# The first five weight chunks split by key tile, and the last addition in halves

## The edit

The first five chunks are loaded, rounded and subtracted in halves of one key tile each, with a semaphore per half and load. Their products go key tile by key tile: both token tiles with x rounded and w rounded, both with the rest of x, both with the rest of w; each group waits only for what it reads. The first piece of x is loaded and split as two key tiles, one after the other. There are 9 warm-up matmuls in place of 13. The very last addition (`fd3`, second token tile) is made in two halves of 256 columns, each with a store of its own.

```diff
-WARM = 13
+WARM = 9
+EARLY = 5
...
-    x_s = signals("x", "", each(8, "x"), each(8, "x"))
+    x_s = signals("x", "", ["x0a"] + each(8, "x"), ["x0a"] + each(8, "x"))
...
+        def load_early(d, k):
+            nc.sync.dma_start(raw[:, d, 512 * k:512 * k + 512], chunks[d][0].w[d][:, k, :]).then_inc(
+                early_landed[d][k], 16)
...
-        for d in range(NR):
+        load("x0a", X32[:, 0:1, :], dr["xT"][:, 0:1, :])
+        load_early(0, 0)
+        load("x0", X32[:, 1:2, :], dr["xT"][:, 1:2, :])
+        load_early(0, 1)
+        for d in range(1, NR):
             load_x(d)
-            load_chunk(d)
+            if d < EARLY:
+                load_early(d, 0)
+                load_early(d, 1)
+            else:
+                load_chunk(d)
...
+                    store(u.index, 1, 0, 256, 0.5)
+                    store(u.index, 1, 256, 512)
...
+        def early(d):
+
+            u, c = chunks[d]
+            h, l = whi[:, d % NH, :], wlo[:, d % NH, :]
+            ps = [product_bank(u, t) for t in range(NT)]
+            for k in range(2):
+                kt, cols = 2 * c + k, slice(512 * k, 512 * k + 512)
+                pe.wait_ge(*hi.at((d, k)))
+                for t in range(NT):
+                    te.matmul(ps[t][:], u.op.hi[:, kt, t * P:(t + 1) * P], h[:, cols], start=(kt == 0), stop=False)
+                pe.wait_ge(*u.op.ready[kt])
+                for t in range(NT):
+                    te.matmul(ps[t][:], u.op.lo[:, kt, t * P:(t + 1) * P], h[:, cols], start=False, stop=False)
+                pe.wait_ge(*lo.at((d, k)))
+                for t in range(NT):
+                    made = te.matmul(ps[t][:], u.op.hi[:, kt, t * P:(t + 1) * P], l[:, cols], start=False,
+                                     stop=(kt == u.kts - 1))
+                    if k == 1:
+                        made.then_inc(*mm.up((d, t)))
...
+        def split_early(d, k):
+            p = slice(512 * k, 512 * k + 512)
+            act.wait_ge(early_landed[d][k], 16)
+            se.activation(whi[:, d % NH, p], raw[:, d, p], ACT.Copy).then_inc(*hi.up((d, k)))
...
+        def split_early(d, k):
+            p = slice(512 * k, 512 * k + 512)
+            dve.wait_ge(*hi.at((d, k)))
+            h, l = whi[:, d % NH, p], wlo[:, d % NH, p]
+            ve.tensor_tensor(l, raw[:, d, p], h.bitcast(F32), ALU.subtract).then_inc(*lo.up((d, k)))
...
+            elif name == "fd3" and t == 1:
+                dve.wait_ge(*ended_mm(name, t))
+                for i, mark in enumerate((0.5, 1)):
+                    d = X[:, 1, 1536 + 256 * i:1792 + 256 * i]
+                    ve.tensor_tensor(d, d, ps[:, 256 * i:256 * i + 256], ALU.add).then_inc(*joined.up((name, mark)))
+                return
```

More of the change, by code:

```diff
@@ L453, in two @@
         return f"t{k // 2 * 2}"
-    xop = operand("A", 16, lambda k: x_s, lambda k: f"x{k // 2}")
+    xop = operand("A", 16, lambda k: x_s, lambda k: f"x{k // 2}" if k else "x0a")
     yc, yd = operand("Y0a", 8, lambda k: yc_s, two), operand("Y1a", 8, lambda k: yd_s, two)
@@ L587, in body, with pieces @@
                              for x in ([(d, 1)] if u.rows or u.flip else [(d, 0), (d, 1)])])
-    hi = Marks(sem("s_hi"), [(0, 0)] + [(d, 1) for d in split_of])
-    lo = Marks(sem("s_lo"), [(0, 0)] + [(d, 1) for d in split_of])
+    def pieces(d):
+        return [(d, k) for k in range(2)] if d < EARLY else [(d, 1)]
+    hi = Marks(sem("s_hi"), [x for d in split_of for x in pieces(d)])
+    lo = Marks(sem("s_lo"), [x for d in split_of for x in pieces(d)])
     OUT_ACT = dict(keep=1, silu=1, sigma=1, gate=1, mem=1, keep2=1, silu2=1, cq=1, fgate=1)
@@ L603, in body @@
     kept = Marks(sem("s_kept"), outs_of(OUT_ACT, 1))
-    joined = Marks(sem("s_joined"), outs_of(OUT_DVE, 0))
+    last = len(chunks) - 1
+    joined = Marks(sem("s_joined"), outs_of(OUT_DVE, 0)[:-1] + [("fd3", 0.5), ("fd3", 1)])
     def emptied(name, t):
@@ L613, in body @@
     raw_landed = [sem(f"s_raw{i}") for i in range(NR)]
-    first_landed = [sem(f"s_first{i}") for i in range(2)]
+    early_landed = [[sem(f"s_early{d}{k}") for k in range(2)] for d in range(EARLY)]
     landed = {}
-    for name in ([f"x{g}" for g in range(8)] + "cc rel oh pp toep b0 b1 b2 b3 conv_rows sgu_rows sgu_w pool_m pool_w x "
+    for name in (["x0a"] + [f"x{g}" for g in range(8)] + "cc rel oh pp toep b0 b1 b2 b3 conv_rows sgu_rows sgu_w pool_m pool_w x "
                  "mem memT ln_rows w2 glw glb".split()):
@@ L621, in landed_raw @@
     def landed_raw(d):
-        return raw_landed[d % NR], 16 * (d // NR + (d % NR > 0))
+        return raw_landed[d % NR], 16 * (d // NR + (d % NR >= EARLY))
     def ended_mm(name, t=1):
@@ L656, in load_chunk @@
             n = u.per * u.n
[L657 to L660, removed]
             if d >= NR and chunks[d - NR][0].rows:
@@ L704, in others, with store @@
             yield
[L706 to L709, removed]
+        def store(n, t, a=0, b=512, name=None):
+            sp.wait_ge(*joined.at((f"fd{n}", t if name is None else name)))
+            nc.sync.dma_start(out[t * P:(t + 1) * P, n * 512 + a:n * 512 + b],
+                              X[:, t, n * 512 + a:n * 512 + b]).then_inc(stored, 16)
         background = Background("sp", {"loads": others()})
@@ L742, in sync_program @@
             if u.kind == "final" and is_last(d):
-                for t in range(NT):
-                    store(u.index, t)
+                store(u.index, 0)
+                if d < last:
+                    store(u.index, 1)
+                else:
+                    store(u.index, 1, 0, 256, 0.5)
+                    store(u.index, 1, 256, 512)
             background.serve(100 * d + 14)
@@ L749, in sync_program @@
                     next_chunks()
-        nc.sync.wait_ge(stored, 16 * NT * 4)
+        nc.sync.wait_ge(stored, 16 * (NT * 4 + 1))
     def tensor_program():
@@ L1243, in product @@
             n, s = u.n, split_no[d] % NH
-            if d:
-                pe.wait_ge(*lo.at((d, 1)))
+            pe.wait_ge(*lo.at((d, 1)))
             for k in range(u.per):
@@ L1253, in product @@
                     kt, x = c * u.per + k, u.k0 + c * u.per + k
-                    if d == 0:
-                        pe.wait_ge(*lo.at((0, k)))
                     tok = slice(t * P, (t + 1) * P)
@@ L1297, in tensor_program @@
             background.catch_up(d)
-            if chunks[d][0].rows:
+            if d < EARLY:
+                early(d)
+            elif chunks[d][0].rows:
                 compressed(d)
@@ L1736, in split @@
                 act.wait_ge(*mm.at((split_of[k - NH], 1)))
[L1737 to L1741, removed]
+            if d < EARLY:
+                split_early(d, 0)
+                split_early(d, 1)
                 return
@@ L1744, in split, with split_x @@
             se.activation(whi[:, k % NH, 0:n], raw[:, d % NR, 0:n], ACT.Copy).then_inc(*hi.up((d, 1)))
[L1746 to L1749, removed]
+        def split_x(name, a, b):
+            act.wait_ge(landed[name], 16)
+            se.activation(xop.hi[:, a:b, :], X32[:, a:b, :], ACT.Copy).then_inc(*x_s["act"].up(name))
+        def split_early(d, k):
+            p = slice(512 * k, 512 * k + 512)
+            act.wait_ge(early_landed[d][k], 16)
+            se.activation(whi[:, d % NH, p], raw[:, d, p], ACT.Copy).then_inc(*hi.up((d, k)))
         def evacuate(u, t):
@@ L1789, in evacuate @@
             made.then_inc(*kept.up((name, t)))
-        for d in range(NH):
-            split_x(d)
-            split(d)
+        split_x("x0a", 0, 1)
+        split_early(0, 0)
+        split_x("x0", 1, 2)
+        split_early(0, 1)
+        for d in range(1, NH):
+            split_x(f"x{d}", 2 * d, 2 * d + 2)
+            split_early(d, 0)
+            split_early(d, 1)
         for d in range(len(chunks)):
@@ L1807, in scalar_program @@
                 if s < 8:
-                    split_x(s)
+                    split_x(f"x{s}", 2 * s, 2 * s + 2)
                 split(s)
@@ L2487, in split, with split_x @@
             n, k = u.per * u.n, split_no[d]
[L2488 to L2498, removed]
+            if d < EARLY:
+                split_early(d, 0)
+                split_early(d, 1)
+                return
+            dve.wait_ge(*hi.at((d, 1)))
+            ve.tensor_tensor(wlo[:, k % NH, 0:n], raw[:, d % NR, 0:n], whi[:, k % NH, 0:n].bitcast(F32),
+                             ALU.subtract).then_inc(*lo.up((d, 1)))
+        def split_x(name, a, b):
+            dve.wait_ge(*x_s["act"].at(name))
+            ve.scalar_tensor_tensor(out=xop.lo[:, a:b, :], in0=X32[:, a:b, :], scalar=1.0,
+                                    in1=xop.hi[:, a:b, :].bitcast(F32), op0=ALU.mult,
+                                    op1=ALU.subtract).then_inc(*x_s["dve"].up(name))
+        def split_early(d, k):
[3 more added lines that the diff above has]
+            ve.tensor_tensor(l, raw[:, d, p], h.bitcast(F32), ALU.subtract).then_inc(*lo.up((d, k)))
```

## What the kernel has to compute

```python
def first_block(x, w_in, ...):
    for l in range(DEPTH):
        h = jnp.einsum('bsd,de->bse', x, w_in[l])
        ...
        x = layer_norm(ALPHA * x + out, ln_g[l], ln_b[l])
    return x

def hybrid_layer(x, ...):
    ...
    gg, uu = jnp.split(hf @ w_gu, 2, axis=-1)
    return x + (jax.nn.silu(gg) * uu) @ w_down
```

## Baseline

| | us |
|---|---|
| median of 3 runs | 2407.92 |
| the profiled execution | 2406.64, span 2405.3 |
| TensorE (PE) busy | 2394.2 (100%) |
| VectorE (DVE) busy | 1491.2 (62%) |
| ScalarE (ACT) busy | 1122.1 (47%) |
| 16 DMA engines, mean busy share, 5 to 10 us / 10 to 20 us | 0.97 / 1.04 |
| moved, 5 to 10 us / 10 to 15 us | 309 / 415 GB/s |
| warm-up matmuls, first start to last end | 1.05 to 5.92 |
| of these, per half us, in 4.00:4.50 / 5.00:5.50 | 4 / 7 |
| from one matmul's start to the next, in the products | 0.23 |
| granted TensorE clock, 0 to 40 us | 1.00 |

### One profiled run, no edit

One profiled execution on the slowest core, in us unless ns is written; L12 is line 12 of the kernel. 1 busy time (PEld: TensorE's weight loads), 2 busy tenths in 40 slices (PEclk: granted clock), 3 DMA queues, 4 the chain that ended last, 5 costly groups with the idle time before them and its releaser, 6 DMA issues.

```text
span 2405.3 us, 28123 instructions
## 1 busy us (share of the span) xinstructions
PE 2394.2 (100%) x11324; PEld 1985.8 (83%) x11324; DVE 1491.2 (62%) x2120; ACT 1122.1 (47%) x1410; POOL 0.2 (0%) x4
## 2 busy tenths in 40 slices
PE   9999999999999999999999999999999999999999
PEld 8888888888888888888888887887888888888887
DVE  5565999865544555576667866876555555554443
ACT  5454444544443444454455555546444444443333
POOL 0000000000000000000000000000000000000000
PEclk9999999999999999999999999999999999999999
DMA  7645666666665766666544545664666666666664
GB/s 267 203 143 184 192 192 193 212 191 211 197 191 161 252 228 193 193 216 191 181 149 150 174 130 191 184 179 136 185 192 189 188 191 188 190 191 188 204 203 141
DMA packets 124942, 452.96 MB, mean 188 GB/s; under 512 B 13771, under 2 KB 15996, under 8 KB 123788
## 3 DMA queue, kind: packets, MB, share of 16 engines
q1 hardware_dynamic: 124812, 451.17, 60.4%
HBM read 448.99 MB, written 2.12 MB: 188 GB/s over the span
## 4 chain that ended last, share of the span: by engine, by line
PE 98%; DVE 1%; ACT 1%; DMA 0%; SPq 0%; issue 0%; ACTq 0%
PE ps L1257 30%; PE ps L1259 30%; PE ps L1258 30%; PE ps L774 2%; PE ps L807 1%; PE ps L788 1%; PE ps L1119 1%; DMA t_raw<-w_in 0%; PE ps L798 0%; DVE t_wlo L2491 0%; PE ps L918 0%; ACT t_whi L1744 0%; PE ps L1289 0%; PE ps L1102 0%; PE ps L1023 0%; PE ps L886 0%
## 5 line engine op out<-in xcount | busy, mean ns | idle before, releaser
L2491 DVE TENSOR_TENSOR t_wlo<-t_raw,t_whi 128x1024 fp32r<-128x1024 f32 (+1 forms) x806 | 982.7, 1222 | 800.6 <-ACT t_whi L1744 797.2
L1744 ACT ACTIVATE t_whi<-t_raw 128x1024 fp32r<-128x1024 f32 x804 | 850.0, 1059 | 1016.8 <-PE ps L1259 997.4
L1257 PE MATMUL ps<-t_whi,t_A 128*128 128x512 f32 (+1 forms) x2496 | 985.7, 395 | 2.4 <-DVE t_wlo L2491 2.3
L1259 PE MATMUL ps<-t_wlo,t_A 128*128 128x512 f32 (+1 forms) x2496 | 969.6, 388 | 0.0
L1258 PE MATMUL ps<-t_whi,t_A 128*128 128x512 f32 (+1 forms) x2496 | 968.2, 388 | 0.0
L1257 PEld LDWEIGHTS ps<-t_whi,t_A 128*128 128x128 f32 x2496 | 469.0, 188 | 99.8 <-issue 5.1
L1259 PEld LDWEIGHTS ps<-t_wlo,t_A 128*128 128x128 f32 x2496 | 468.6, 188 | 97.8
L1258 PEld LDWEIGHTS ps<-t_whi,t_A 128*128 128x128 f32 x2496 | 469.3, 188 | 91.1
L1257 PE MATMUL ps<-t_whi,t_Y0a 128*128 128x512 f32 x576 | 225.2, 391 | 0.0
L1259 PE MATMUL ps<-t_wlo,t_Y0a 128*128 128x512 f32 x576 | 224.2, 389 | 0.0
L1258 PE MATMUL ps<-t_whi,t_Y0a 128*128 128x512 f32 x576 | 224.1, 389 | 0.0
(11 more groups left out here) (319 smaller groups left out, 1227.4 us busy)
## 6 DMA issues: line engine op xcount, KB each, us to landing
t_raw<-w_in SPq DMA_DIRECT2D x375, 512.0 KB, 4.1
t_raw<-w_gu SPq DMA_DIRECT2D x176, 512.0 KB, 3.6
t_raw<-w_down SPq DMA_DIRECT2D x88, 512.0 KB, 4.2
t_raw<-w_branch SPq DMA_DIRECT2D x64, 512.0 KB, 4.2
t_raw<-w_out SPq DMA_DIRECT2D x64, 512.0 KB, 4.1
t_raw<-w_ck SPq DMA_DIRECT2D x16, 512.0 KB, 3.6
t_raw<-w_cv SPq DMA_DIRECT2D x16, 512.0 KB, 4.4
t_raw<-w_cq SPq DMA_DIRECT2D x8, 512.0 KB, 3.6
```

The source lines that it names most:

```text
L1257: te.matmul(ps[:, 0:n], u.op.hi[:, x, tok], h[:, k, :], start=(kt == 0), stop=False)
L1259: made = te.matmul(ps[:, 0:n], u.op.hi[:, x, tok], l[:, k, :], start=False, stop=(kt == u.kts - 1))
L1744: se.activation(whi[:, k % NH, 0:n], raw[:, d % NR, 0:n], ACT.Copy).then_inc(*hi.up((d, 1)))
L2491: ve.tensor_tensor(wlo[:, k % NH, p], raw[:, d % NR, p], whi[:, k % NH, p].bitcast(F32), ALU.subtract).then_inc(*lo.up(name))
```

## Forecast, written ahead of the run

The prediction took TensorE to bound the kernel from 11.17 us on. It summed 2407.9 - 2.4 (earlier chunk 1) + 0.3 (chunk 5) - 0.1 (last addition) = 2405.7 us, range 2404.2 to 2407.4.

## Measured

New time over old: 0.9986, so close to no change.

The kernel takes 2404.99 us (median of 14 runs) against 2407.78 us before in the same comparison (14 runs): ratio 0.9986, 95% interval 0.998 to 0.9993. The profiled span went from 2405.3 to 2402.8 us. By the medians the gain is 2.8 us, by the two profiled executions 2.5 us. That is a tenth of a per cent, less than the spread of the runs of one kernel (2404.22 to 2411.33 us before, 2402.35 to 2407.43 after), so what follows is read from marks in the traces. The first is the start of chunk 5, the first chunk that both kernels load and split whole; the second is the start of the last addition.

What follows compares the result with a forecast made beforehand.

Steps and rivals of the forecast that it cites:

- the first term: Opening: chunk 1's products wait only for the rounded half and begin at about 8.7 us, 2.4 us earlier than 11.17.
- the end moves by as much as the last opening wait moves: Whole kernel: the last opening wait, before chunk 1, sets the end, plus what the last addition and store give.
- The 0.3 us taken off for chunk 5: Chunk 5, still whole: rest ready at 19.65 us, wanted at 19.6; five more DMA issues could delay it; 0.3 us lost.
- the way to a loss: Opening: halved transfers land so much later that the opening is longer than before; chance of slower 0.02.
- Charging nothing for the shorter warm-up: Opening: warm-up ends near 5.0 us, after matmuls reached their faster rate at 4.5, so it costs nothing.
- The last addition in halves: End of kernel: halving the 0.69 us addition lets a smaller last store go earlier, 0.1 us gained.
- TensorE busy all the time after the opening: From 11.17 us on: TensorE bounds the kernel and never waits after its 2.0 us of opening waits.
- way to a gain over 0.2%: After the opening: earlier start brings forward waits counted as TensorE busy time, giving 2402.8 us; chance of over 0.2% faster 0.04.

## Looking back

### Why the prediction came out right, and where its steps missed

The prediction was 2405.7 us with 2404.2 to 2407.4 around it, and within 0.2% of the time before; measured are 2404.99 us against 2407.78, ratio 0.9986 (0.998 to 0.9993). By the traces the gain is 2.5 us, by the medians 2.8; 2.2 were forecast.

**The main cause.** Before the change TensorE waited in the opening for whole chunks to land (8.79 us for chunk 1), be rounded (1.06) and have their rest taken (1.23), and from 11.17 us to chunk 5 it had no pause. In halves, and with the rounded products first, chunk 1 starts at 8.81 us and chunks 2 to 4 follow without a pause. Chunk 5, the first that comes whole in both kernels, starts at 19.90 in place of 22.18 us. That is 2.28 us, or 2.57 by a second execution of the changed opening, in which chunk 5 started at 19.61. From chunk 5 to the last addition both kernels take the same, 2379.96 and 2379.91 us.

**The size of the first term held.** The prediction had the first half of chunk 1 land near 8.0 us and its products start at 8.7, 2.4 us earlier than before. Its rounding began at 8.09, and the products started at 8.81, 2.36 us earlier. Chunk 0 also ends just then (its second half was rounded at 7.25), as forecast.

**The reading that the end moves by as much as the last opening wait moves was too short.** The prediction took the wait ahead of chunk 1 as the last one and let the end of the kernel follow it. That holds only because chunks 2 to 4 are halved too. With only chunks 0 and 1 in halves, chunk 1 still started at 8.94 us, but TensorE then waited 1.7 us for the whole rest of chunk 2, chunk 5 started at 21.85 and the time was that of before (2408.59 against 2408.12 us, ratio within 0.9988 to 1.0007). With four chunks in halves it started at 20.97. Before the change the rests of chunks 2, 3 and 4 were ready at 13.73, 15.70 and 17.72 us for products that started at 14.02, 16.74 and 19.46: a slack of 0.3, 1.0 and 1.7 us, all less than the 2.36 us that chunk 1 moved:

```profile
12.50 1.23 DVE L2491 TENSOR_TENSOR t_wlo<-t_raw,t_whi 128x1024 fp32r<-128x1024 f32 x1 [0.79 <-ACT t_whi L1744]
...
14.02 0.39 PE L1257 MATMUL ps<-t_whi,t_A 128*128 128x512 f32 x1
...
14.47 1.23 DVE L2491 TENSOR_TENSOR t_wlo<-t_raw,t_whi 128x1024 fp32r<-128x1024 f32 x1
...
16.49 1.23 DVE L2491 TENSOR_TENSOR t_wlo<-t_raw,t_whi 128x1024 fp32r<-128x1024 f32 x1 [0.19 <-ACT t_whi L1744]
...
16.74 0.39 PE L1257 MATMUL ps<-t_whi,t_A 128*128 128x512 f32 x1
...
19.46 0.39 PE L1257 MATMUL ps<-t_whi,t_A 128*128 128x512 f32 x1
```

The slack grows because from chunk 2 on a chunk with its piece of x lands about every 1.97 us and TensorE takes 2.72 us for one. Chunk 5 (rest at 19.65, product at 22.18 before the change) is the first with enough, 2.5 us, and the first that can come whole. Of the later chunks the prediction checked chunk 5 alone. It reached the right sum because the change halves just the chunks that it didn't check, and chunk 5 is where the limit ends up; that is luck in the reasoning, not a step that it had worked out.

**The 0.3 us taken off for chunk 5 was too much.** The prediction had chunk 5, which still comes whole, ready at 19.65 and wanted at 19.6 (its own numbers, 8.7 and four times 2.7, give 19.5), and feared that five more load instructions would push it back. 0.08 us was lost there (2.36 at chunk 1, 2.28 at chunk 5). Its rest was ready 0.2 us later than before (19.85 against 19.65), which is inside the scatter of the other kernels' profiles (19.3 to 20.0), so a delay by the five more load instructions can't be told apart. The halved transfers landing later, which the prediction named as the way to a loss, didn't happen either.

**Which part carries it.** With halves but every half waiting for its rest, chunk 5 started at 20.49 (1.69 us gained); with chunks 1 to 4 whole and the rounded products first, at 21.67 (0.51 us). In these single executions the halves carry about three quarters of the 2.28 us.

**Charging nothing for the shorter warm-up came out right for a wrong reason.** The prediction let the warm-up of 9 matmuls end near 5.0 us, after the matmuls had reached their faster rate at 4.5 us. In the profile after the change they did not reach it then: the 9 matmuls (18 records in the profile, two for each) lasted until 5.26 us, and from the first pair of products to the next 0.82 us passed, where such pairs are 0.46 us apart later. It cost nothing, because TensorE stood idle for 0.50 us before chunk 0's second half anyway. The shorter warm-up may even give something: with 13 warm-up matmuls put back alone, they lasted until 6.63 us, chunk 0 started at 6.39 in place of 4.91 and chunk 5 at 20.13. The first piece of x put back in one gave 20.17. Both together gave 20.33. Against a scatter of 0.3 us between executions of one opening (19.61 and 19.90) these two parts are too small to be told from chance one by one; the prediction had put neither into its sum.

**The last addition in halves** was counted with 0.1 us. It gives about 0.2 us: from the last addition to the end of the span it is 2.99 us (2.94 to 3.0 in the eight profiles with halves), with addition and store whole 3.17, before the change 3.16.

**The prediction had TensorE busy all the time after the opening, and it is not.** Behind the first 40 us its waits for results of ScalarE and VectorE sum up to 4.7 us before the change and to 4.7 us after it, so they moved along with the rest. The prediction's way to a gain over 0.2%, waits hidden in TensorE's busy time that an earlier start brings forward, didn't show: the middle of the kernel differs by 0.05 us. Its price of 2402.8 us had no working.

### What to carry to other kernels

When an engine is busy from some point on, a gain in the opening lasts to the end, but the wait that the profile shows last is often only the front of a row of limits, each with a little slack. Work out for each following piece when it is ready and when it would be wanted after the shift; split finely until the piece whose slack covers the whole split, and no further. Differences of a tenth of a per cent are best read from marks in the trace, one behind the opening and one ahead of the tail, since the long middle varies more from execution to execution than the change gives.

### What the runs showed of the hardware that was not expected

**The middle of the kernel varies with short falls of the clock.** The same instructions from chunk 5 to the last addition took 2379.96 and 2379.91 us in the profiles of before and after, 2379.78 to 2381.35 in four of the others, and 2383.12 to 2384.56 in another four. The mean granted clock of those executions was 0.999, 0.998 to 0.999, and 0.997 to 0.998. The difference lies in a few places, looked for in stretches of 50 us. From 1450 to 1500 us the granted clock is 0.97 before and after the change. In the two slowest executions (whole chunks with the rounded products first, and x whole with 13 warm-up matmuls) it is 0.90 there, with 294 and 295 matmul records in place of 308 and 313, and 0.97 from 1600 to 1650 us, where before and after show 1.00. An estimate from these shares is 50 x (0.97 - 0.90) + 50 x (1.00 - 0.97) = 5.0 us; measured are 4.6. With the tail put back alone, the stretch from 1490 to 1495 us has a granted clock of 0.50, the level of 1.2 GHz; TensorE was busy without a pause in the 20 us ahead of it. The spread of 4.8 us (2379.78 to 2384.56) is twice the change's gain; it is why single times here (2410.5 us for the kernel with whole chunks, 2409.11 for the one with x whole) say nothing about their openings.

**When the first matmuls speed up is not fixed.** With 13 warm-up matmuls before the change, 13 of the 26 records (two for each matmul) ran from 3.98 to 5.91 us, that is in 1.93 us; seven lay in the half microsecond after 5.00, four in the one before 4.50. In two kernels with the change but 13 of them, the last 12 records took 2.65 and 2.44 us. The windows of the profile give a granted clock of 1.00, the level of 2.4 GHz, in all of these stretches, so the faster rate doesn't show in that column and must be read from the distances. The windows of these two kernels, first with 13 warm-up matmuls alone, then with x whole as well (window, us, PE busy and matmuls, granted clock, DMA share, GB/s):

```profile
5.00:5.50 0.50, 0.50 (x5) 1.00 0.83 250
5.50:6.00 0.50, 0.50 (x4) 1.00 0.60 217
```

```profile
5.00:5.50 0.50, 0.50 (x5) 1.00 0.84 279
5.50:6.00 0.50, 0.50 (x4) 1.00 0.97 283
```

The Trainium skill, TensorE: Matmul & The Clock Gate, Part 1 (the clock gate), says that how many matmuls run at the lower clock at the start of a kernel varies from run to run. These traces agree in that the start differs from execution to execution: the faster rate was there from about 4.5 us in one and not before about 6.4 us in two. That the clock is the cause isn't shown here, as the granted clock reads 1.00 throughout. A warm-up sized on one profile can therefore be in the way in the next execution.

**A small first load takes 2.3 us.** The first half piece of x, 128 KB, is issued at 0.73 us and its rounding starts at 3.03 us:

```profile
0.73 0.39 SPq L655 DMA_DIRECT2D t_H<-xT  x1
```

```profile
3.03 0.42 ACT L1783 ACTIVATE t_A<-t_H 128x256 fp32r<-128x256 f32 x1 [1.02 <-DMA t_H<-xT]
```

The Trainium skill, DMA: Bandwidth & Descriptors, Anatomy of one DMA, fits about 2.0 us plus bytes over 436 GB/s for loads issued by GpSimd; an estimate from it is 2.3 us for these 128 KB. The load here was issued by SyncE and took as long, until its reader started. The whole first piece, 256 KB, took longer than the estimate of 2.6 us by the same fit: in the three profiles with x's first piece whole its rounding started 2.8 to 3.2 us after the issue.
